# Expert-row gathers issued from a loop, each with its list of rows copied to a fixed place first

**Trace summary.** The page is one execution under the profiler, slowest core; times in us unless marked ns, Lnnn a source line. Parts: engine busy times, 40 slices in busy tenths (PEclk is TensorE's granted clock), DMA queues, the critical chain, the costliest instruction groups (busy, mean ns, idle before and its releaser), DMA issues.

```text
span 1980.2 us, 17368 instructions
## 1 busy us (share of the span) xinstructions
PE 1472.7 (74%) x5550; PEld 879.1 (44%) x5550; DVE 1330.3 (67%) x2996; ACT 431.3 (22%) x978; POOL 651.5 (33%) x549
## 2 busy tenths in 40 slices
PE   8979998775556677698776867788877765655675
PEld 7968776542222244444434534545444432222221
DVE  5653225888999846354775676676786589789775
ACT  2247521112111121321122122222211211121111
POOL 5620003333433423132332432233233333344551
PEclk9989999897777898899877978888988888778888
DMA  6611237998999989878868997987887999999996
GB/s 251 256 60 69 92 144 301 369 380 354 379 371 379 375 342 364 341 277 360 322 248 363 400 371 300 393 355 299 326 330 317 393 368 417 370 383 379 423 422 276
DMA packets 89123, 639.54 MB, mean 323 GB/s; under 512 B 10033, under 2 KB 10562, under 8 KB 11986
## 3 DMA queue, kind: packets, MB, share of 16 engines
q0 software_dynamic: 73728, 536.90, 67.5%
q1 hardware_dynamic: 13248, 94.38, 12.1%
q10 hardware_dynamic: 2066, 7.24, 1.1%
HBM read 637.43 MB, written 1.05 MB: 322 GB/s over the span
## 4 chain that ended last, share of the span: by engine, by line
PE 45%; DVE 30%; DMA 13%; issue 5%; ACT 4%; POOL 2%; DVEq 0%; ACTq 0%; POOLq 0%
PE acc L931 18%; DMA ring<-in_experts,eidx 12%; DVE ring L1754 11%; PE bank L463 10%; PE bank L475 4%; PE bank L517 3%; POOL ring L976 2%; DVE diag L1742 2%; DVE X L1748 2%; PE bank L449 1%; DVE pick_tmp L1506 1%; DVE pick_tmp L1516 1%; DVE pick_tmp L1504 1%; PE bank L549 1%; DVE pick_tmp L1501 1%
## 5 line engine op out<-in xcount | busy, mean ns | idle before, releaser
L931 PE MATMUL acc<-ring,diag 128*128 128x512 f32 x1536 | 803.2, 681 | 414.2 <-DVE diag L1742 414.1
L976 POOL DMA_INDIRECT ring<-in_experts,eidx x512 | 585.4, 1143 | 1252.9 <-PE acc L931 960.4
L931 PEld LDWEIGHTS acc<-ring,diag 128*128 128x128 f32 x1536 | 324.2, 219 | 870.9 <-DVE diag L1742 520.9
L1754 DVE CUSTOM_DVE_ANT_0 ring<-ring,hn 128x1024 f32<-128x1024 f32 x512 | 620.6, 1219 | 90.4 <-DMA ring<-in_experts,eidx 84.2
L1320 ACT ACTIVATE act_dot<-dot 128x1 f32<-128x1 f32 x512 | 101.6, 202 | 895.3 <-DVE dot L1754 895.1
L1742 DVE TENSOR_SCALAR diag<-const,act_dot,gates 128x128 f32<-128x128 f32 x384 | 131.5, 343 | 147.0 <-ACT act_dot L1320 147.0
L463 PE MATMUL bank<-wring,hT 128*128 128x256 f32 (+1 forms) x896 | 210.8, 394 | 2.3 <-ACT hT L1063 1.4
L463 PEld LDWEIGHTS bank<-wring,hT 128*128 128x128 f32 (+1 forms) x896 | 169.4, 192 | 39.1 <-issue 6.2
L1748 DVE SCALAR_TENSOR_TENSOR X<-ring,weight,X 128x1024 f32<-128x1024 f32 x128 | 164.9, 1289 | 4.6
L475 PE MATMUL bank<-hT,wring 128*128 128x128 f32 (+1 forms) x1152 | 132.9, 277 | 5.1 <-ACT hT L1063 2.9
L475 PEld LDWEIGHTS bank<-hT,wring 128*128 128x128 f32 x1152 | 131.4, 192 | 10.1 <-ACT hT L1063 3.9
(11 more groups left out here) (219 smaller groups left out, 1186.8 us busy)
## 6 DMA issues: line engine op xcount, KB each, us to landing
wring<-in_weights SPq DMA_DIRECT2D x88, 1024.0 KB, 9.0
ring<-in_experts,eidx POOLq DMA_INDIRECT x512, 11.7
ring<-in_na_bias ACTq DMA_DIRECT2D x1, 1536.0 KB, 7.4
gain<-in_gain ACTq DMA_DIRECT2D x3, 512.0 KB, 6.7
const<-in_const ACTq DMA_DIRECT2D x1, 1472.0 KB, 7.2
X<-in_x SPq DMA_DIRECT2D x2, 512.0 KB, 4.5
out<-hn SPq DMA_DIRECT2D x2, 512.0 KB
ring<-in_dil_mask ACTq DMA_DIRECT2D x1, 768.0 KB, 4.3
```

The costliest lines, as they stand in the source:

```text
L931: ins = nc.tensor.matmul(acc[:, half, :], diag[:, s, :], ring[:, s, D + half * 512:D + (half + 1) * 512], start=False, stop=False)
L976: nc.gpsimd.indirect_dma_start(out=ring[:, s, :], out_offset=None, in_=table, in_offset=bass.IndirectOffsetOnAxis(ap=eidx[:, tile, n:n + 1 ...
L1754: nc.vector.tensor_tensor_reduce(out=u, in0=u, in1=hn[:, t, :], scale=1.0, scalar=0.0, op0=ALU.mult, op1=ALU.add, accum_out=dot[:, s:s + 1 ...
```

**Old kernel.**

| | before |
|---|---|
| median of 3 runs | 1978.56 us (1976.65 to 1982.4) |
| the profiled execution's own time | 1982.4 us |
| span in the profile | 1980.2 us |
| busy: TensorE matmul, VectorE, GpSimd, ScalarE | 74%, 67%, 33%, 22% |
| granted TensorE clock, mean | 0.873 |
| bytes moved, mean rate | 639.54 MB, 323 GB/s |
| queue of the gathers, share of 16 DMA engines | 67.5% |

**Task.**

```python
def block(args):                       # second block; the first one is alike
    xt, e, g = args                    # rows, 128 picked experts of each, 128 gates of each
    act = jax.nn.gelu(jnp.einsum('nkd,nd->nk', expert_u[e], xt), approximate=False)
    return jnp.einsum('nk,nkd->nd', g * act, expert_v[e])
```

**Change tried.** GpSimd's 512 unrolled gathers become loops on the chip: in each of the four phases four loops, one for each group of picked experts, over turns of the ring (the first turn of phase 0 stays unrolled). The loop's counter gives the values of the waits and the place of the rows' numbers. Each gather gets two instructions ahead of it on GpSimd: a copy of its 128 row numbers from `eidx` into a place of the slot, `slot_idx`, with a signal that GpSimd waits for, and an addition of a 128x1 tile to itself. The gather takes its rows' numbers from `slot_idx`. The wait for `merged` now stands behind the first wait for the picked experts.

```diff
--- before.py
+++ after.py
@@ -58,7 +58,7 @@
 PHASES = 4
 PAIR_HEADS = 2
 PICKS = PEER_HEADS // PAIR_HEADS
-PICK_SLOTS = SLOTS // PICKS
+PICK_ITERS = ITERS // PICKS
 WSLOTS = 4
 UNIT = 2048
 HALF = UNIT // 2
@@ -189,9 +189,11 @@
         w_gu = sb("w_gu", [GLA_HEADS * GLA_DK])
         eidx = sb("eidx", [TILES, SLOTS], U32)
         gates = sb("gates", [TILES, SLOTS])
+        slot_idx = sb("slot_idx", [RING], U32)
         dot = sb("dot", [RING])
         act_dot = sb("act_dot", [RING])
         weight = sb("weight", [len(DVE_SLOTS)])
+        fence = sb("fence", [1])
         stat = sb("stat", [32])
         hstat = sb("hstat", [2, QK_HEADS])
         amax = sb("amax", [4])
@@ -939,6 +941,10 @@
 
         @block.gpsimd
         def _(pool):
+            nc.gpsimd.memset(fence[:, :], 0.0).then_inc(sem("fence_set"), 1)
+            pool.wait_ge(sem("fence_set"), 1)
+
+
             for k in range(N_SPLIT):
                 if k < TILES:
 
@@ -961,21 +967,34 @@
             cols = cst("na_cols").unsqueeze(1).to_broadcast([P, NA_HEADS * 6, GRID_W])
             nc.gpsimd.tensor_tensor(bias, bias, cols, ALU.add).then_inc(sem("bias_ready"), 1)
 
-            pool.wait_ge(sem("merged"), 2)
+            def gather(table, tile, it, i, s):
+
+                nc.gpsimd.tensor_copy(slot_idx[:, s:s + 1], eidx[:, tile, bass.ds(i * RING + s, 1)]).then_inc(sem("idx_copied"), 1)
+                pool.wait_ge(sem("idx_copied"), it * RING + s + 1)
+
+                nc.gpsimd.tensor_tensor(fence[:, :], fence[:, :], fence[:, :], ALU.add)
+                nc.gpsimd.indirect_dma_start(
+                    out=ring[:, s, :], out_offset=None, in_=table,
+                    in_offset=bass.IndirectOffsetOnAxis(ap=slot_idx[:, s:s + 1], axis=0)).then_inc(sem(f"row_in{s}"), 16)
+
             for phase in range(PHASES):
                 tile = PHASE_TILE[phase]
                 table = a["experts1"] if phase < 2 else a["experts2"]
-                for n in range(SLOTS):
-                    if n % PICK_SLOTS == 0:
-                        pool.wait_ge(sem("experts_picked"), phase * PICKS + n // PICK_SLOTS + 1)
-                    s, it = n % RING, phase * ITERS + n // RING
-                    if it:
-
-                        users, signal = (DVE_SLOTS, "slot_free_dve") if s in DVE_SLOTS else (PE_SLOTS, "slot_free")
-                        pool.wait_ge(sem(signal), (it - 1) * len(users) + users.index(s) + 1)
-                    nc.gpsimd.indirect_dma_start(
-                        out=ring[:, s, :], out_offset=None, in_=table,
-                        in_offset=bass.IndirectOffsetOnAxis(ap=eidx[:, tile, n:n + 1], axis=0)).then_inc(sem(f"row_in{s}"), 16)
+                for g in range(PICKS):
+                    pool.wait_ge(sem("experts_picked"), phase * PICKS + g + 1)
+                    first = g * PICK_ITERS
+                    if phase == 0 and g == 0:
+
+                        pool.wait_ge(sem("merged"), 2)
+                        for s in range(RING):
+                            gather(table, tile, 0, 0, s)
+                        first = 1
+                    with pool.Fori(first, (g + 1) * PICK_ITERS) as i:
+                        for s in range(RING):
+
+                            users, signal = (DVE_SLOTS, "slot_free_dve") if s in DVE_SLOTS else (PE_SLOTS, "slot_free")
+                            pool.wait_ge(sem(signal), (i + (phase * ITERS - 1)) * len(users) + users.index(s) + 1)
+                            gather(table, tile, i + phase * ITERS, i, s)
 
 
         @block.sync
```

**Outcome.** Change in run time: +1.4%.

The changed kernel takes 2008.40 us, the median of 4 runs (2005.92 to 2011.12), against 1979.41 us before (4 runs). The ratio is 1.0144, with a 95% interval of 1.013 to 1.016: 29.0 us slower. The profiled execution has a span of 2007.8 us.

A forecast was written before the change was run, and what follows sets the result against it. Transfers were taken to bound phases 0 and 3, with GpSimd's latency counting only on the chain: 14 to 32 us, partly absorbed, counted as 15 us. Predicted 1994 us, 8 times in 10 between 1978 and 2024 us.

The forecast's parts named there:

- The change removes nothing that an engine waited for.: On GpSimd: unrolled gathers were issued 0.3 us apart without any longer gap, so no loading of code showed.
- The price of the two instructions, 0.4 to 0.8 us per gather: On GpSimd, each gather: two 128x1 instructions at 0.105 us each plus two or three parts of a 0.3 us issue gap.
- The addition counts only where GpSimd's latency is on the chain: GpSimd holds 2% of the chain of waits, about 40 us, or 35 to 40 gathers; queued rows absorb part.
- the sum: GpSimd's 35 to 40 gathers on the chain at 0.4 to 0.8 us each: 14 to 32 us, counted as 15 us.
- In phases 0 and 3 the transfers themselves bound the ring: Gather slots, phases 0 and 3: transfers of about 2.8 us per gather exceed GpSimd's step, grown from 1.3 to 1.9 us.
- The rival, that the later issue is hidden everywhere and quicker transfers give 1972 us,: DMA queues hold enough transfers everywhere, and steadier bursts make them slightly quicker: about 1972 us; chance of faster 0.15.

**Why the prediction was right on direction and range, and where its steps missed.**

The prediction said 1994 us, in a range of 1978 to 2024 us, slower with a chance of 0.60. It came out at 2008.4 us, 1.44% slower and clear of the noise: the direction and the range held, but the loss was 29 us where 15 were counted.

**The main cause.** Each gather got two small instructions on GpSimd that read SBUF, a copy and an addition, between the freed slot and the gather. With the loop undone and these two kept, the kernel took 2010.4 us, against 1979.2 us without them; with the two put ahead of the wait for the slot, and all else kept, 1988.2 us. So 22 of 31 us come from where they stand: they delay the first gather of a burst (the gathers that follow a long wait for a slot) by 1.3 us on average behind the freed slot. The remaining 9 us stay wherever the two stand. What is seen with them is a wider spacing of the gathers inside a burst; that the spacing is their cause is an inference.

**"The change removes nothing that an engine waited for."** Right. With the loop alone undone the time did not fall (2010.4 against 2008.4 us), so neither the loop's register work and branches nor the unrolled code is seen to count here.

**The price of the two instructions, 0.4 to 0.8 us per gather.** This is the step that was mis-sized. It was worked out from a memset of 128x1 that took 0.105 us and reads nothing. Undisturbed, copy and addition take 0.20 and 0.19 us, and with the gaps the gather starts 0.61 us behind the copy: inside the estimate. But on average they took 0.454 and 0.325 us, and the first gather of a burst started 1.26 us late, because they wait for VectorE. One that starts beside VectorE's dot product of gathered rows or its accumulation of them into X, which both read two tensors in SBUF, mostly ends with that instruction (a copy of 0.58 us ended 0.05 us after the dot product beside it): 242 such copies took 0.715 us on average, the other 270 took 0.221 us. Memsets in the same places, which read nothing, were at most 0.342 us long where the copies reached 2.535 us, and cost 13.7 us in place of 31.2. The Trainium skill, SBUF — State Buffer, section "Who interferes with whom", has this rule: a VectorE instruction with two SBUF inputs contends with a GpSimd instruction that reads SBUF and not with one that only writes it. The traces agree: 1.14 us for the addition beside such an instruction and 0.19 us without one, and 0.157 us for a memset beside one and 0.161 us without.

**"The addition counts only where GpSimd's latency is on the chain", some 35 to 40 gathers, a part absorbed.** The mechanism was right, since putting the work ahead of the wait gave most of the time back. Its counted 15 us are 25 gathers at 0.6 us, the middle of its price. By the fit over the experiments, a delay of 1 us at the start of every burst cost 17 to 19 us. So the delay was twice the price, on about seven tenths of the gathers counted: 22 us for the 15. That the loss still lies between the 14 and 32 us that the sum gave before absorption is in part luck, as it also holds some 9 us that the sum did not have.

**"In phases 0 and 3 the transfers themselves bound the ring", with GpSimd's step at about 1.9 us under their 2.8 us.** This step failed. The expert layer runs as four phases of 128 gathers, and by the ends of the phases they lost 7.3, 9.3, 6.2 and 4.8 us, from one profile of each kernel: phases 0 and 3 did not absorb it. GpSimd's step, the time from one gather to the next where that is under 4 us, was 2.2 us on average, 1.7 us before: more than the 1.9 us, but under the 2.8 us. What the step missed is the start of a burst. In phase 0 too the queue of transfers runs empty while VectorE picks experts: from 484 to 486 us of the kernel before, the DMA engines were busy 0.01 of the time, and the stage's mean share of 0.94 hides it. In the change they were busy 0.03 and 0.11 of the time from 488 to 492 us, and 0.99 from there on. With copy and addition ahead of the wait, phase 0 ended at 698.5 us, against 698.3 us before and 705.8 us with them behind it: by these profiles the loss of this phase is the delay at the start of the bursts.

**The rival, that the later issue is hidden everywhere and quicker transfers give 1972 us,** had no support: VectorE waited 118.3 us for gathered rows, against 84.2 us before, and the gathers' transfers took 1353 us of the 16 engines' time, against 1337 us.

What stays open: how the 22 us of delay divide into the fixed 0.61 us and the waits for VectorE was measured only by the memsets, whose undisturbed delay is 0.51 us. By that run the waits are about half of the loss, but the gather behind the memsets is itself slowed beside VectorE (1.45 us for the first of a burst, 1.17 us before), so their 13.7 us are not the price of two instructions free of VectorE. No run kept the two reading instructions in place and took VectorE's part away. What makes the remaining 9 us is open too.

**What to carry to other kernels.**

When work is added to an engine that hands out transfers, look at whether it stands before or behind the wait for the freed buffer: the same instructions cost 31 us behind it and 9 us ahead of it. Price a small GpSimd instruction by what VectorE does beside it, not by an undisturbed row: 0.2 us can be 1.1 us. And a DMA share near 1 for a stage (0.94 here) can hide stretches with an empty queue (0.01); look at the start of each burst.

**What the runs showed of the hardware that was not expected.**

An indirect gather is itself slowed on GpSimd beside an instruction of VectorE with two SBUF inputs: it took 0.99 us where none ran at its start (501.84 in the timeline of the change), and 1.80 us where it started at 489.46 during the dot product of 489.18, ending 0.86 us after that ended. The kernel before shows the same (1.81 us for the gather at 487.27 us). Over all gathers of the change, the 134 that started beside one took 1.70 us on average and the other 378 took 1.02 us. The added instructions that wait for VectorE end together with VectorE's instruction, and the gather behind them then often starts under the next one: the mean gather went from 1.143 to 1.195 us, and the first gather of a burst from 1.17 to 1.71 us.
